# A mixture-of-experts layer: gate/up in one pass over the weights, further token groups first, down product behind the next expert's gate/up

### What is the reference?

```python
def expert_block(args):
    xb, e = args
    gu = xb @ w_gate_up[e] + b_gate_up[e]          # (rows, 1024) @ (1024, 2048), gate/up interleaved
    gate = jnp.minimum(gu[:, 0::2], SWIGLU_LIMIT)
    up = jnp.clip(gu[:, 1::2], -SWIGLU_LIMIT, SWIGLU_LIMIT)
    act = gate * jax.nn.sigmoid(SWIGLU_ALPHA * gate) * (up + 1.0)
    return act @ w_down[e] + b_down[e]             # (rows, 1024) @ (1024, 1024)
ys = lax.map(expert_block, (xs, block_e)).reshape(n_pad, d)
out = jax.ops.segment_sum(ys * row_w[:, None], row_tok, num_segments=t + 1)
```

### Which lines change?

The stream of pieces takes the down pieces of item s-1 behind the gate/up pieces of item s. TensorE's order becomes: gate/up of the further groups of item i, then gate/up of its pair in one pass over the four pieces (two PSUM banks together, each slot freed as it is passed), then the down product of item i-1 between the transposes of item i. The activations, the index and gate columns and the one-hot columns get more buffers. `await_part`, which waits for a piece to land, is not in the diff; `slot_of` is.

```diff
+        STREAM = [(0, j) for j in range(4)]
+        for s in range(1, NE + 1):
+            if s < NE:
+                STREAM += [(s, j) for j in range(4)]
+            STREAM += [(s - 1, j) for j in (4, 5)]
+        place_of = {piece: n for n, piece in enumerate(STREAM)}
...
             for n in range(SLOTS, NE * PARTS):
-                i, j = (n - SLOTS) // PARTS, (n - SLOTS) % PARTS
+                i, j = STREAM[n - SLOTS]
                 if j < 4:
                     sp.wait_ge(gu_free, 4 * i + j + 1)
                 else:
                     sp.wait_ge(down_free, 2 * i + j - 3)
...
             def slot_of(i, j):
-                return ORDER[(i * PARTS + j) % SLOTS] if isinstance(i, int) else ORDER[j]
+                return ORDER[place_of[i, j] % SLOTS] if isinstance(i, int) else ORDER[j]
...
             def quad_gu(i, f, x):
-                if f == 0:
-                    await_y(i)
+                if f == 0 and (not isinstance(i, int) or i > 1):
+                    pe.wait_ge(quad_read, i - 1 if isinstance(i, int) else i)
...
+            def pair_gu(i, x):
...
+                for k in range(KD):
+                    w = gu_tile(slot_of(i, k // 2))
+                    if k % 2 == 0:
+                        await_part(i, k // 2)
+                    for p in range(2):
+                        for h in range(2):
+                            q = 2 * p + h
+                            last = nc.tensor.matmul(sc_bank[p][h * PAIR:(h + 1) * PAIR, :], x[:, k, 0:PAIR],
+                                                    w[:, k % 2, q * 512:(q + 1) * 512], start=False, stop=(k == KD - 1))
+                    if k % 2 == 1:
+                        last.then_inc(gu_free, 1)
...
+            for i in range(NE + 1):
...
+                    pe.wait_ge(xt_ready, i + 1)
+                    when(flags[i][0], lambda: quad_gu(i, 0, xgT[i % 2]))
+                    when(flags[i][1], lambda: quad_gu(i, 1, xgT[i % 2]))
+                    pair_gu(i, xgT[i % 2])
...
+                if i > 0:
+                    down_first(i - 1)
+                if i < NE:
+                    pe.wait_ge(rows_ready, i * 2 + 1)
+                    turn_pair(0)
+                if i + 1 < NE:
+                    pe.wait_ge(gu_used, 2 * i + 2)
+                    transpose_x(i + 1)
+                if i > 0:
+                    await_part(i - 1, 5)
+                    if i < NE:
+                        pe.wait_ge(quads_ready, i + 1)
+                    when(flags[i - 1][0], lambda: quad_down(i - 1, 0))
+                    when(flags[i - 1][1], lambda: quad_down(i - 1, 1))
+                    pair_down(i - 1, 2, 0).then_inc(down_free, 1)
+                    pair_down(i - 1, 2, 1)
+                if i < NE:
+                    pe.wait_ge(rows_ready, i * 2 + 2)
+                    when(flags[i][0], lambda: turn_quads(i))
+                    turn_pair(1)
+                if i > 0:
+                    pair_down(i - 1, 3, 0)
+                    pair_down(i - 1, 3, 1).then_inc(down_free, 1)
```

More of the change, by code:

```diff
@@ L101, in hybrid_layer @@
         quad_ut = [big[:, 9728 + 256 * j:9984 + 256 * j] for j in range(2)]
-        actT = part(big[:, 5120:6144], 4, 2, P)
+        actT = [part(big[:, o:o + 1024], 4, 2, P) for o in (5120, 10240)]
         ysb = big[:, 6144:7168]
@@ L108, in hybrid_layer @@
         ident3b = big[0:3 * NE, 8992:9008].bitcast(BF16)
-        esel = [big[0:3 * NE, 9008 + 32 * j:9040 + 32 * j].bitcast(BF16) for j in range(4)]
+        esel = [big[0:3 * NE, 9008 + 32 * j:9040 + 32 * j].bitcast(BF16) for j in range(6)]
         ordcmp = part(big[:, 6144:7168], NE, NE)
         itemcmp = part(big[:, 9216:9216 + NX * NE], NX, NE)
-        itemcmp2 = part(big[:, 9792:9792 + NX * NE], NX, NE)
+        itemcmp2 = part(big[:, 9728:9728 + NX * NE], NX, NE)
         w_r = part(big[:, 10368:10624], KD, NE)
@@ L178, in hybrid_layer @@
         rank0 = sb("rank0", [P, NE * NT])
-        idx = [sb(f"idx{j}", [BLK, 1], I32) for j in range(4)]
-        gate = [sb(f"gate{j}", [BLK, 1]) for j in range(4)]
+        idx = [sb(f"idx{j}", [BLK, 1], I32) for j in range(6)]
+        gate = [sb(f"gate{j}", [BLK, 1]) for j in range(6)]
         bank = [ctx.enter_context(nc.psum_tensor(f"bank{i}", [P, 512], F32)) for i in range(8)]
@@ L279, in hybrid_layer @@
         y_part = sem("y_part")
+        quad_read = sem("quad_read")
         scattered = sem("scattered")
@@ L353, in load @@
             def load(n, e=None):
-                load_part(n // PARTS if e is None else e, n % PARTS, n % SLOTS)
+                i, j = STREAM[n]
+                load_part(i if e is None else e, j, n % SLOTS)
             sp.wait_ge(proj_done, 20)
@@ L385, in _ @@
                     sp.wait_ge(down_free, 2 * i + j - 3)
-                if n == FIXED * PARTS:
+                at, part_at = STREAM[n]
+                if at < FIXED:
+                    load(n)
+                    continue
+                if (at, part_at) == (FIXED, 0):
                     sp.wait_ge(order_ready, 1)
-                if n >= FIXED * PARTS and n % PARTS == 0:
-                    e = sp.value_load(item_e[0:1, n // PARTS:n // PARTS + 1], min_val=0, max_val=NE - 1)
-                load(n, e if n >= FIXED * PARTS else None)
+                if part_at in (0, 4):
+                    e = sp.value_load(item_e[0:1, at:at + 1], min_val=0, max_val=NE - 1)
+                load(n, e)
             sp.wait_ge(items_ready, 1)
@@ L520, in _ @@
                 if i + 2 < NE:
-                    by_count(i + 2, gather, idx[(i + 2) % 4])
-                pool.wait_ge(y0_ready, i + 1)
-                pool.wait_ge(y1_ready, i + 1)
-                if i > 0:
-                    pool.wait_ge(scattered, i * 16)
-                pause(1)
-                by_count(i, scatter, idx[i % 4])
+                    pool.wait_ge(paused, 2 + i + max(0, i - 1))
+                    pool.wait_ge(idx_ready, i + 3)
+                    pool.wait_ge(xt_done, i + 2)
+                    pause(0)
+                    by_count(i + 2, gather, idx[(i + 2) % 6])
+                if i > 0:
+                    pool.wait_ge(y0_ready, i)
+                    pool.wait_ge(y1_ready, i)
+                    if i > 1:
+                        pool.wait_ge(scattered, (i - 1) * 16)
+                    pool.wait_ge(paused, 2 + min(i + 1, NE - 2) + i - 1)
+                    pause(1)
+                    by_count(i - 1, scatter, idx[(i - 1) % 6])
             pool.wait_ge(items_ready, 1)
@@ L730, in _ @@
             act.wait_ge(count_ready, 1)
-            for i in range(NE):
+            flags = [None] * NE
+            for i in range(NE + 1):
                 if i == FIXED:
                     act.wait_ge(order_ready, 1)
[L734 to L748, removed]
-                if i > 0:
[L750 to L757, removed]
@@ new lines, in _ @@
+                if i < NE:
+                    flags[i] = act.value_load(more_sb[0:1, i:i + 1], min_val=0, max_val=1)
+                    sigmoid(i, 0)
+                    sigmoid(i, 1)
+                    with act.If(flags[i]):
+                        quad_sigmoid(i)
+                    with act.Else():
+                        act.sem_inc(quad_s, 2)
+                    act.wait_ge(turned, 2 * i + 1)
+                    copy_pair(0, i % 2).then_inc(act_ready, 1)
+                if i > 0:
+                    if i > 1:
+                        act.wait_ge(scattered, (i - 1) * 16)
+                    act.wait_ge(down_free, 2 * i - 1)
+                    with act.If(flags[i - 1]):
+                        quad_y((i - 1) % 6)
+                    with act.Else():
+                        act.sem_inc(y_part, 4)
@@ L759, in _ @@
+                if i < NE:
+                    act.wait_ge(turned, 2 * i + 2)
+                    with act.If(flags[i]):
+                        copy_quads(i % 2)
+                        copy_pair(1, i % 2).then_inc(act_ready, 1)
+                    with act.Else():
+                        copy_pair(1, i % 2).then_inc(act_ready, 1)
+                if i > 0:
+                    act.wait_ge(down_free, 2 * i)
+                    pair_y((i - 1) % 6)
             act.wait_ge(items_ready, 1)
@@ L1116, in list_extras, with pair_read, pair_act @@
                 dve.wait_ge(items_ready, 1)
[L1118 to L1131, removed]
+            def pair_read(i):
+                dve.wait_ge(gu_free, i * 4 + 4)
+                for p in range(2):
+                    pairs = sc_bank[p][:, :].rearrange("p (n r) -> p n r", r=2)
+                    nc.vector.tensor_scalar(g_tile[p], pairs[:, :, 0], LIMIT, None, ALU.min).then_inc(g_ready, 1)
+                    nc.vector.tensor_scalar(u_tile[p], pairs[:, :, 1], LIMIT, -LIMIT, ALU.min, ALU.max).then_inc(gu_used, 1)
+            def pair_act(i):
+                for p in range(2):
+                    dve.wait_ge(gu_used, i * 2 + (p + 1))
```

(168 more changed lines are left out.)

54 lines of the change are left out of this document (29 added, 25 removed).

### What did one profiled run look like?

One profiled execution on the slowest core, in us unless ns is written; L12 is line 12 of the kernel. 1 busy time (PEld: TensorE's weight loads), 2 busy tenths in 40 slices (PEclk: granted clock), 3 DMA queues, 4 the chain that ended last, 5 costly groups with the idle time before them and its releaser, 6 DMA issues.

```text
span 1436.2 us, 18998 instructions
## 1 busy us (share of the span) xinstructions
PE 1311.2 (91%) x6926; PEld 517.4 (36%) x6926; DVE 470.3 (33%) x1292; ACT 261.3 (18%) x598; POOL 135.9 (9%) x182
## 2 busy tenths in 40 slices
PE   7999997988799999979898979989898989998983
PEld 4445545555233333323232323333232323232321
DVE  2024446536532332313232322223231323232212
ACT  2034445331010111101010101011010101010102
POOL 1000000045010001000000101010100000010100
PEclk9999998999799999999999999999999999999997
DMA  8131111045799999999999999999999999999993
GB/s 294 58 118 59 59 59 59 1 157 231 262 414 384 400 394 393 407 396 403 396 402 401 395 396 392 406 395 406 401 394 400 391 390 404 402 395 399 394 368 130
DMA packets 57277, 452.67 MB, mean 315 GB/s; under 512 B 10089, under 2 KB 10089, under 8 KB 24145
## 3 DMA queue, kind: packets, MB, share of 16 engines
q1 hardware_dynamic: 47360, 424.88, 73.0%
q0 software_dynamic: 6176, 16.79, 4.9%
q10 hardware_dynamic: 3600, 9.07, 1.7%
HBM read 438.24 MB, written 16.79 MB: 317 GB/s over the span
## 4 chain that ended last, share of the span: by engine, by line
PE 69%; DMA 26%; DVE 2%; ACT 1%; issue 1%; SPq 0%; POOLq 0%; DVEq 0%; ACTq 0%
DMA ring<-in_w_gate_up_dram 24%; PE bank L1464 22%; PE bank L1511 9%; PE bank L1488 8%; PE bank L1264 8%; PE bank L1346 4%; PE bank L1261 4%; PE bank L1526 4%; PE bank L1424 2%; PE bank L1284 1%; PE bank L1321 1%; PE bank L1303 1%; PE bank L1454 1%; PE bank L1494 1%; DMA h_rows<-ring 1%
## 5 line engine op out<-in xcount | busy, mean ns | idle before, releaser
L1464 PE MATMUL bank<-ring,big 128*64 128x512 f32 x2048 | 484.0, 617 | 63.4 <-DMA ring<-in_w_gate_up_dram 60.7
L1464 PEld LDWEIGHTS bank<-ring,big 128*64 128x64 f32 x2048 | 144.8, 140 | 343.2 <-issue 250.8
L1511 PE MATMUL bank<-ring,big 128*64 128x512 f32 x1024 | 235.5, 597 | 0.0
L1124 DVE TENSOR_SCALAR big<-bank 128x256 f32<-128x256 f32 x64 | 27.2, 425 | 366.4 <-PE bank L1464 366.4
L1488 PE MATMUL bank<-ring,big 128*32 128x512 f32 x1024 | 118.7, 618 | 0.0
L1264 PE MATMUL bank<-ring 128*128 128x512 f32 x256 | 112.6, 597 | 0.0
L1511 PEld LDWEIGHTS bank<-ring,big 128*64 128x64 f32 x1024 | 68.7, 136 | 121.0 <-issue 114.2
L704 ACT ACTIVATE big<-big 128x256 f32<-128x256 f32 x64 | 26.7, 417 | 364.0 <-DVE big L1124 364.0
L462 POOL TENSOR_TENSOR pausing<-onesrow 1x1 f32<-1x1 f32 x65 | 12.8, 197 | 845.7 <-PE bank L1424 569.1
L1160 DVE TENSOR_SCALAR big<-bank,gate 64x512 f32<-64x512 f32 x32 | 24.1, 752 | 178.6 <-PE bank L1511 178.3
L712 ACT COPY big<-bank 128x256 f32<-128x256 f32 x64 | 24.2, 377 | 281.7 <-PE bank L1494 281.7
(11 more groups left out here) (198 smaller groups left out, 1081.1 us busy)
## 6 DMA issues: line engine op xcount, KB each, us to landing
ring<-in_w_gate_up_dram SPq DMA_DIRECT2D x128, 2048.0 KB, 27.0
ring<-in_w_down_dram SPq DMA_DIRECT2D x64, 2048.0 KB, 25.5
ring<-in_w_in_dram SPq DMA_DIRECT2D x6, 2048.0 KB, 14.4
ring<-in_w_out_dram SPq DMA_DIRECT2D x2, 2048.0 KB, 8.1
ring<-in_x_dram SPq DMA_DIRECT2D x4, 512.0 KB, 6.0
ring<-negc_rows ACTq DMA_DIRECT2D x1, 2048.0 KB, 7.3
h_rows<-ring ACTq DMA_DIRECT2D x4, 512.0 KB, 4.2
acc_rows<-ring ACTq DMA_DIRECT2D x4, 512.0 KB, 10.5
```

The source lines that it names most:

```text
L1464: last = nc.tensor.matmul(sc_bank[p][h * PAIR:(h + 1) * PAIR, :], x[:, k, 0:PAIR], w[:, k % 2, q * 512:(q + 1) * 512], start=False, stop=( ...
L1511: last = nc.tensor.matmul(down_bank[half * PAIR:(half + 1) * PAIR, :], actT[:, q // 2, jj, (q % 2) * PAIR:(q % 2 + 1) * PAIR], w[:, q % 2, ...
```

### What were the times without the change?

| | |
|---|---|
| time, median of three | 1436.76 us |
| profiled execution | 1438.05 us, span 1436.2 us |
| TensorE busy | 1311.2 us (91%) |
| VectorE, ScalarE, GpSimd busy | 470.3, 261.3, 135.9 us |
| DMA | 452.67 MB, mean 315 GB/s |
| weight loads | 192 of 2 MB (128 gate/up, 64 down) |
| the chain that ended last | TensorE 69%, DMA 26% |

### Did it help?

New time over old: 1.0105, so slower.

The changed kernel takes 1452.53 us (median of 4 runs, 1449.41 to 1454.22) against 1436.99 us beside it: ratio 1.0105, interval 1.0091 to 1.0119. It is 15.5 us slower, where 8 us faster was forecast; the time lies outside the range. The profiled execution took 1454.22 us, with a span of 1452.1 us; it is the slowest of the four.

The account below looks back on a forecast made before the run. The prediction took the kernel, where the change acts, to be bound by the stream of expert weights. From 1436.8 us it took 2.8 us at the start and 5 us at the end, giving 1429 us, range 1420 to 1439.

Parts of the forecast that it names:

- The long middle should not get shorter: Between the two ends: byte and matmul counts stay, so better TensorE order only gives longer weight waits; no time saved.
- The sum: Whole kernel: 1436.8 us less 2.8 at the start and 5 at the end, giving 1429 us.
- The first slot is freed some 3 us earlier, worth 2.8 us.: At the start, share 0.44 in 385:390: one pass frees the first ring slot earlier, worth up to 2.8 us of streaming.
- 5 us saved of the 17.5 us at the end.: Behind the stream's end: down pieces last in the stream leave gate/up of the last expert nearly done; 5 us saved.
- The late waits: At the end, await_part's old count makes gate/up wait two pieces further on; only 5 of 17.5 us expected saved.
- The slower side: In 432 to 612 us, stalls of 1 us or more per block and later waits starve the stream: about 1445 us; 0.15.

### Why was the prediction wrong?

The forecast was 8 us faster, 1429 us. The kernel became 15.5 us slower, 1452.5 us.

**The main cause.** The time is set by the stream of expert weights, and the change made it run dry. It loads the down pieces of an expert behind the next expert's gate/up and computes them there too, so two of the nine ring slots, which used to come free before the next expert, stay closed through its gate/up. Of the pieces that could be in flight while TensorE worked through a large expert, three were left instead of five. Between 400 and 472 us the DMA engines moved 304 GB/s instead of 398, which is 17.0 us of streaming, more than the whole loss. Nothing was issued from 394.7 to 414.6 us, where before the two down slots of the first expert were refilled at 405.3 and 407.9 us. Closing these two slots with one extra wait, in a kernel that had the one pass over gate/up but kept the down product and the stream in their old places, took it from 1440.1 to 1448.0 us, and the same stretch from 370 to 327 GB/s. That is 7.9 us, half of the loss and the largest part that a single edit brought about. The hole behind 404 us came back there with TensorE busy 7.92 of 8 us, so it needs no idle engine. With the same wait for the first two experts alone the kernel took 1443.6 us (2.1 us over the kernel without it when each is set beside its own runs of the kernel before, 3.4 us as measured), so most of the 7.9 us was lost behind the first experts there, in holes that are small and single.

**The rest of the loss.** The waits for a landed piece still counted in the old order and so waited for pieces two places further on; with that put right the changed kernel took 1446.75 us, 4.9 to 5.8 us less, and streamed 401 instead of 397 GB/s from 472 us on. The one pass with the further groups first, without the deferral, cost 4 us by itself (1440.1 us, ratio 1.0029). 7.9 + 5.8 + 4 = 17.7 against 15.5 us measured. They need not add exactly: with the slots closed for the first two experts alone, 7.8 us more of stream were lost by 472 us, and the time was only 2.1 to 3.4 us longer.

**"The long middle should not get shorter", and no term for it getting longer.** This is the step that failed. The limit was named rightly: the DMA share was 1.01 at about 400 GB/s, and TensorE's waits for weights ahead of gate/up fell by more than half while the kernel slowed. But a full stream was taken as a fixed rate. In these runs it held only while free slots were there for the next loads; where none was, the rate fell to 57 GB/s (452 to 460 us). The sum counted when gate/up slots come free and left out that down slots come free later: the term stood at nothing, and 17.0 us of streaming were lost between 400 and 472 us. Shorter windows of the trace before had a warning: its share was already 0.86 in 452 to 460 us, right behind the further groups of a large expert, so the ring had little to spare there.

**"The first slot is freed some 3 us earlier, worth 2.8 us."** Right in kind: the first load into a freed gate/up slot went out at 384.3 instead of 388.7 us, and from 372 to 400 us the rate rose from 340 to 394 GB/s, 3.8 us of streaming. It was lost right behind, when the next slots came late.

**"5 us saved of the 17.5 us at the end."** Wrong: nothing was saved. The stream was 15.5 us late at 1396 us and the span grew by 15.9 us; from the landing of the last weight piece to the end it took 32.3 us instead of 29.7 us. The last gate/up waited for down pieces that it does not read (2.25 and 1.31 us ahead of its last two pieces, the last at 1408.99 us), and then two down products and two scatter-adds followed. The late waits had been seen, but priced as a smaller gain. With them put right that end took 27.4 us, 2.3 us less than before, and the last scatter-add was issued at 1422.76 instead of 1432.02 us, most of it because the stream itself ended sooner. So even then the gain at the end is half of what was forecast.

**The slower side.** The prediction named it, at 1445 us and a chance of 0.15: stalls at large experts and a smaller lead of the loads starve the stream. The kind was right and the place nearly so (400 to 472 instead of 432 to 612 us, in which TensorE was not full all the way: 34.05 of 36 us in 540 to 576), but the cause it gave, stalls and late waits, is not the main one, which is the slots held closed. It deserved more. The two further groups of a large expert take 7.04 us each, and with the first piece of the pair behind them TensorE frees no slot for about 18 us; three pieces of 5.2 us (2 MB at 400 GB/s) last 15.6 us, five last 26 us. This count gives a hole of 2 to 3 us and so the sign, not the size: in 444 to 460 us the shares of 0.70 and 0.25 are 8.4 us of stream.

**What stays open.** Between 400 and 472 us 17.0 us were lost in the changed kernel and 12.8 us with the closed slots but no deferral. In that stretch of the changed kernel TensorE also stood idle for 5.9 us, in a branch over the further groups that took 5.4 us, and its clock then read 0.50 (the lower level, 1.2 GHz) in 404 to 412 us. Without that idle time the load of 414.6 us would have gone out at about 409 us (an estimate from these rows), so the branch has a part in the first of the two holes; the second, at 444 to 460 us, came with TensorE busy at full clock. Nesting the two conditions did not shorten that branch (6.6 us idle, 1455.05 us), so what it costs was not measured. No run gave the changed kernel itself its two slots back, and why one pass alone costs 4 us was not tested.

### What carries over to other kernels?

In a kernel bound by a ring of loads, count before any reordering how many slots are free for loads at each moment, and for how many microseconds of the stream they last; compare with the longest stretch in which the compute engine frees none. Work that is deferred keeps its operands, and each slot held through the longest stretch takes one piece (5.2 us of stream here) from the lead, even if the compute engine has less idle time for it. Do not add up holes to get the time: judge by how far the stream is behind at its end. When the order of a stream changes, every wait that counts its pieces must change with it.

### What did the runs show of the hardware that was not expected?

Some branches on TensorE took microseconds while the DMA engines were full. The trace's branch records of TensorE: before, 7 of 161 took over 1 us, 21.1 us together; in the changed kernel 16 did, 70.7 us together, between 2.2 and 6.5 us each, 15 of them those over the further groups; 29.9 us of it shows as TensorE idle ahead of the bias matmuls. In the kernel with one pass and no deferral, where that branch stands at the head of a block too, it was 10 and 29.1 us, so the place alone does not explain it. The Trainium skill ("Runtime: NRT & Kernel Launch", section on instruction fetch mechanics) says that a taken branch whose target lies outside the window already fetched has to wait for a DMA fetch of the instructions; a wait of 5.4 us for a branch beside DMA engines at a share of 1.03 (400:404) and 0.92 (404:408) is in line with that, but no run here showed the fetch itself.

Over the 924 us of the long stretch the stream had 397 to 401 GB/s at a share of 1.00 to 1.01, in seven kernels with different orders of work; none went past it.
